# Down projections of a decoder block: seven products in place of eight for part of the sum

## What was changed

For pairs 1, 2 and 3 of the output tiles, the first eight hidden tiles are no longer taken by plain units. Per pair, seven products of four tiles each take their place, with sums of weight quarters and sums of the hidden tiles; pair 0 stays plain. The units are put in a new order: all of pair 0, two units of pair 1, group 1, and so on.

```diff
-DOWN_K = [(0, 8), (8, 7), (15, 7)]
+DOWN = ([(0, e, k0, kt) for k0, kt in ((0, 8), (8, 7), (15, 7)) for e in range(2)]
+        + [(pair, e, k0, kt) for pair in (1, 2, 3) for e in range(2) for k0, kt in ((8, 7), (15, 7))])
+GROUP_AT = {1: 8, 2: 11, 3: 14}
+DOWN_ORDER = (1, 2, 6, 7, 5, 3, 4)
```

TensorE:

```diff
-                with pe.Fori(0, 2) as i:
-                    for j in range(12):
-                        k0, kt = DOWN_K[j % 3]
-                        multiply_unit(u_b + j, 12 * i, o_b + j // 3, 4 * i, kt, ...)
+                def group(pair):
+                    for m in DOWN_ORDER:
+                        hi_w, lo_w = group_weights(u_b, pair, m)
+                        hi, lo = group_operand(m)
+                        pe.wait_ge(product_split.sem, product_split.at(group_count(n, pair, m)))
...
+                        for k in range(QUART):
+                            for i, (wt, v) in enumerate(((hi_w, hi), (hi_w, lo), (lo_w, hi))):
+                                mm = nc.tensor.matmul(ps[:, bank, 0:HALF], wt[:, k, :], v[:, k, :], ...)
+                        mm.then_inc(product_done.sem, 1)
+                for i in range(8):
+                    plain(i)
+                group(1)
+                for i in range(8, 11):
+                    plain(i)
+                group(2)
+                for i in range(11, 14):
+                    plain(i)
+                group(3)
+                for i in range(14, DOWN_UNITS):
+                    plain(i)
```

ScalarE, in the down projections:

```diff
+                def high_quarter(pair, m):
...
+                    if m in (5, 3, 4):
+                        done(pair, {5: 1, 3: 2, 4: 6}[m])
+                    else:
+                        act.wait_ge(unit_done, SPLITS + u_b + GROUP_AT[pair] - (2 if m in (1, 7) else 1) + 1)
+                    nc.scalar.activation(group_weights(u_b, pair, m)[0], group_quarter(m), ACT.Copy
+                                         ).then_inc(product_hi.sem, 1)
...
+                high(1)
+                high_sum(7)
+                high(2)
+                high_sum(6)
+                high_sum(4)
+                high(3)
+                high_sum(5)
+                for i in range(4, 8):
+                    high(i)
+                group(1)
```

VectorE, the sums of hidden tiles (each 128x1040) and the order of work; `low(i)` splits unit i, `low_sum` makes the low part of a sum, `take` adds an output tile to x, `next_xg` makes `xg`:

```diff
+                low(1)
...
+                nc.vector.tensor_tensor(t4, part(1, 1, 0), part(1, 1, 1), ALU.add)
+                link(nc.vector.tensor_tensor(group_t1, part(0, 1, 0), part(0, 1, 1), ALU.add))
+                summed(nc.vector.tensor_tensor(t3, t4, group_t1, ALU.subtract))
...
+                link(nc.vector.tensor_tensor(group_t1, group_t1, part(0, 0, 0), ALU.subtract))
+                low(2)
+                summed(nc.vector.tensor_tensor(group_t1, group_t1, part(0, 0, 1), ALU.subtract))
...
+                summed(nc.vector.tensor_tensor(t2, t4, group_t1, ALU.subtract))
...
+                link(nc.vector.tensor_tensor(t4, part(1, 0, 0), t2, ALU.subtract))
+                summed(nc.vector.tensor_tensor(t4, t4, part(1, 0, 1), ALU.add))
+                low_sum(7, 1)
+                low(3)
+                low_sum(6, 2)
+                low_sum(4, 3)
+                low_sum(5, 4)
+                low(4)
+                low(5)
+                low(6)
...
+                take(0, 0)
+                low(7)
+                take(0, 1)
+                group(1)
+                low(8)
+                take(1, 0)
...
+                group(3)
+                low(14)
+                low(15)
+                if n == 1:
+                    for c in range(3):
+                        next_xg(c)
+                low(16)
+                if n == 1:
+                    for c in range(3, 6):
+                        next_xg(c)
+                low(17)
+                take(3, 0)
+                if n == 1:
+                    next_xg(6)
+                    rest_unit(U_DT, 0, DT)
+                take(3, 1)
+                if n == 1:
+                    next_xg(7)
```

VectorE within a group makes the four sums of weight quarters, splits the seven quarters and adds four partial results to x. The first pair of the gate and up products, on ScalarE, with the matching low parts on VectorE:

```diff
                 keep_p1(0)
+                high_product(n, u_a, 3)
                 high_hidden(3)
-                high_product(n, u_a, 3)
-                high_operand(n, 3)
-                high_operand(n, 4)
                 for k in range(PRODUCTS + 3):
...
                     if 0 < k < PRODUCTS - 3:
                         high_product(n, u_a, k + 3)
+                    if k in (2, 3):
+                        high_operand(n, k + 1)
...
-                    if k in (2, 3):
-                        low_operand(n, k + 1)
+                    if k in (3, 4):
+                        low_operand(n, k)
```

More of the change, by code:

```diff
@@ L114, in place, with down_position, group_position @@
             3: 7 * pair + 5 + late, 4: 7 * pair + 6 + late}[m]
+def down_position(i):
+    return i + 4 * sum(i >= at for at in GROUP_AT.values())
+def group_position(pair):
+    return GROUP_AT[pair] + 4 * (pair - 1)
 PRODUCT = {place(pair, m): (pair, m) for pair in range(PAIRS) for m in range(1, 8)}
@@ L321, in half_of @@
         def half_of(u0):
-            return (u0 + (u0 >= U_FFN1B) + (u0 >= U_FFN2B)) % SPLITS
+            for begin in (U_FFN1B, U_FFN2B):
+                if begin <= u0 < begin + DOWN_UNITS:
+                    return (begin + (begin == U_FFN1B) + down_position(u0 - begin)) % SPLITS
+            return (u0 + (u0 >= U_FFN1B)) % SPLITS
         def high(u0):
@@ L630, in product_bank, with part_of, at_xg, hidden @@
             return ((6, 2, 3), (4, 5, 7))[pair % 2][n]
+        def part_of(v, at, n):
+            return v[:, :, :].rearrange("p k t -> p (k t)")[:, at:at + n]
+        sums_at, tail_at = QUART * HALF, 3 * QUART * HALF
+        group_t = [[part_of(v, sums_at * c, sums_at).rearrange("p (k t) -> p k t", k=QUART) for v in (xg_hi, xg_lo)]
+                   for c in range(3)]
+        def at_xg(name, shape, which, at):
+            return nc.alloc_sbuf_tensor_at(name, shape, F32, offset=arena_at + ARENA + 4 * (DT * T * which + at))
+        group_made = [at_xg(f"group_made{c}", [P, QUART, HALF], 1, sums_at * c) for c in range(3)]
+        group_t1 = at_xg("group_t1", [P, QUART, HALF], 0, tail_at)[:, :, :]
+        group_raw = [at_xg(f"group_raw{e}", [P, DT, P], e, tail_at) for e in range(2)]
+        group_s3 = silu[:, 0:QUART * P].rearrange("p (k m) -> p k m", k=QUART)
+        def hidden(second, h, low):
+            return hid[:, QUART * second:QUART * second + QUART, low, HALF * h:HALF * h + HALF]
+        def group_operand(m):
+            if m in (6, 7, 4):
+                return group_t[(6, 7, 4).index(m)]
+            second, h = {1: (0, 0), 5: (0, 1), 2: (1, 0), 3: (1, 1)}[m]
+            return hidden(second, h, 0), hidden(second, h, 1)
+        def group_operand_made(m):
+            return group_t1 if m == 5 else group_made[(6, 7, 4).index(m)][:, :, :]
+        def group_quarter(m):
+            if m == 7:
+                return group_s3
+            e, second = {1: (0, 0), 6: (0, 0), 2: (0, 1), 3: (0, 1), 5: (1, 0), 4: (1, 1)}[m]
+            return group_raw[e][:, QUART * second:QUART * second + QUART, :]
+        def group_weights(u_b, pair, m):
+            n = DOWN_ORDER.index(m) + 1
+            r, at = (half_of(u_b) + group_position(pair) + n // 2) % SPLITS, QUART * (n % 2)
+            return w_hi[:, r, at:at + QUART, :], w_lo[:, r, at:at + QUART, :]
+        def group_count(n, pair, m):
+            return PER_BLOCK * (n - 1) + PRODUCTS + 7 * (pair - 1) + DOWN_ORDER.index(m) + 1
+        def down_bank(pair, e):
+            return 2 if e else 6 * (pair % 2)
+        def group_keep(m):
+            return rstd[:, 0:HALF] if m == 1 else rstd[:, HALF:T]
         def p6_keep(pair):
@@ L679, in _, with load_group @@
                 sp.sem_inc(kept, 16)
+            def load_group(n, wd, pair):
+                for e in range(2):
+                    sp.dma_start(group_raw[e][:, :, :], wd[:, 2 * pair + e, 0:DT, :]).then_inc(group_landed, 16)
             def ffn_loads(n, u_a, u_b):
@@ L684, in ffn_loads @@
                     load_unit(u_a + j, 0, (wg, wu)[j % 2][:, j // 2, :, :], DT)
-                first = PRODUCTS * (n - 1)
+                first = PER_BLOCK * (n - 1)
                 for pair in range(PAIRS):
@@ L700, in ffn_loads @@
                     sp.dma_start(x[:, k, :], (ins["x_t"] if n == 1 else x_kept)[:, k, :]).then_inc(x_again, 16)
-                for j in range(4):
-                    sp.wait_ge(product_split.sem, product_split.at(first + place(PAIRS - 2 + j // 2, 4) + 1))
-                    k0, kt = DOWN_K[j % 3]
[L704 to L708, removed]
-                    for j in range(12):
-                        k0, kt = DOWN_K[j % 3]
-                        load_unit(u_b + j, 12 * i, wd[:, ds(i * 4 + j // 3, 1), k0:k0 + kt, :].rearrange("p o k m -> p (o k) m"), kt)
+                for i, (pair, e, k0, kt) in enumerate(DOWN):
+                    if i == 9:
+                        sp.wait_ge(operand_split.sem, operand_split.at(OPERANDS_PER_BLOCK * n))
+                        load_group(n, wd, 1)
```

(166 more changed lines are left out.)

131 lines of the change are left out of this document (100 added, 31 removed).

## What the kernel has to compute

```python
def swiglu(x, w_gate, w_up, w_down):
    return (jax.nn.silu(x @ w_gate) * (x @ w_up)) @ w_down

def block(x, lp, past):
    x = x + 0.5 * swiglu(rmsnorm(x, lp["ffn1_norm"]), lp["ffn1_w_gate"], lp["ffn1_w_up"], lp["ffn1_w_down"])
    m, new_state = mix_layer(rmsnorm(x, lp["mix_norm"]), lp, past)   # attention, SSD, short conv: untouched here
    x = x + m
    x = x + 0.5 * swiglu(rmsnorm(x, lp["ffn2_norm"]), lp["ffn2_w_gate"], lp["ffn2_w_up"], lp["ffn2_w_down"])
    return x, new_state
```

## Baseline

| what | value |
|---|---|
| median of 3 runs | 1374.96 us (1373.78 to 1376.32) |
| profiled execution: its own time | 1376.55 us |
| its span in the trace | 1374.8 us |
| TensorE busy | 1357.2 us, 99% of the span, 11,252 matmuls |
| VectorE busy | 956.4 us, 70% |
| ScalarE busy | 641.9 us, 47% |
| chain that ended last | TensorE 81%, VectorE 9%, ScalarE 3% |
| TensorE's granted clock | 0.999 of full speed |

### Profiler output for the unedited kernel

The page is one execution under the profiler, slowest core; times in us unless marked ns, Lnnn a source line. Parts: engine busy times, 40 slices in busy tenths (PEclk is TensorE's granted clock), DMA queues, the critical chain, the costliest instruction groups (busy, mean ns, idle before and its releaser), DMA issues.

```text
span 1374.8 us, 28345 instructions
## 1 busy us (share of the span) xinstructions
PE 1357.2 (99%) x11252; PEld 1330.7 (97%) x11252; DVE 956.4 (70%) x1398; ACT 641.9 (47%) x1101; POOL 180.5 (13%) x196
## 2 busy tenths in 40 slices
PE   9999999999999999999999999999999999999999
PEld 8999999999999999999998899999999999999999
DVE  7999998333356657475787999775567998993332
ACT  6556666222344535362232887543244666662211
POOL 1000000011100000007700110110120000003553
PEclk9999999999999999999999999999999999999999
DMA  5232234433432213328946665655342223246774
GB/s 187 93 115 102 93 123 133 124 100 106 121 93 62 92 47 106 97 82 307 350 159 207 188 191 155 199 171 184 122 127 91 93 94 122 93 145 202 213 213 148
DMA packets 73473, 194.21 MB, mean 141 GB/s; under 512 B 8496, under 2 KB 18192, under 8 KB 73248
## 3 DMA queue, kind: packets, MB, share of 16 engines
q1 hardware_dynamic: 60352, 155.82, 34.9%
q0 software_dynamic: 9568, 30.69, 8.1%
q10 hardware_dynamic: 3456, 6.39, 1.2%
HBM read 166.68 MB, written 19.90 MB: 136 GB/s over the span
## 4 chain that ended last, share of the span: by engine, by line
PE 81%; DVE 9%; ACT 3%; issue 3%; DMA 2%; SPq 1%; DVEq 0%; ACTq 0%
PE ps L551 50%; PE ps L2292 25%; PE ps L2563 3%; DVE w_lo L523 1%; DMA stage<-in_w_in 1%; DVE spl L1648 1%; PE ps L2339 1%; SPq L731 1%; PE ps L2368 1%; DMA gates_kept<-prod 1%; SPq L733 1%; PE ps L2533 1%; DVE spl_lo L1655 0%; PE ps L2537 0%; ACT lg L1047 0%
## 5 line engine op out<-in xcount | busy, mean ns | idle before, releaser
L523 DVE TENSOR_TENSOR w_lo<-stage,w_hi 128x1024 fp32r<-128x1024 f32 (+1 forms) x155 | 201.1, 1297 | 165.5 <-ACT w_hi L518 164.4
L518 ACT ACTIVATE w_hi<-stage 128x1024 fp32r<-128x1024 f32 (+1 forms) x155 | 160.1, 1035 | 312.1 <-PE ps L551 239.9
L551 PE MATMUL ps<-xg_hi,w_hi 128*128 128x260 f32 x1360 | 280.8, 288 | 2.1 <-DVE w_lo L523 0.9
L551 PE MATMUL ps<-xg_hi,w_lo 128*128 128x260 f32 x1360 | 274.9, 284 | 0.0
L551 PE MATMUL ps<-xg_lo,w_hi 128*128 128x260 f32 x1360 | 274.6, 284 | 0.0
L551 PE MATMUL ps<-hid,w_hi 128*128 128x260 f32 x1408 | 225.9, 283 | 0.0
L551 PEld LDWEIGHTS ps<-xg_hi,w_hi 128*128 128x128 f32 x1360 | 210.5, 190 | 9.9 <-issue 5.9
L551 PEld LDWEIGHTS ps<-xg_lo,w_hi 128*128 128x128 f32 x1360 | 210.8, 190 | 0.0
L551 PEld LDWEIGHTS ps<-xg_hi,w_lo 128*128 128x128 f32 x1360 | 210.7, 189 | 0.0
L551 PEld LDWEIGHTS ps<-hid,w_hi 128*128 128x128 f32 x1408 | 192.8, 188 | 0.0
L2292 PE MATMUL ps<-xg_hi,w_hi 128*128 128x260 f32 x576 | 164.1, 285 | 5.4 <-DVE w_lo L1335 2.5
(11 more groups left out here) (366 smaller groups left out, 2155.7 us busy)
## 6 DMA issues: line engine op xcount, KB each, us to landing
stage<-in_w_in SPq DMA_DIRECT2D x69, 512.0 KB, 4.9
stage<-in_ffn_w_gate SPq DMA_DIRECT2D x31, 512.0 KB, 4.1
stage<-in_ffn_w_up SPq DMA_DIRECT2D x31, 512.0 KB, 3.8
stage<-in_ffn_w_down SPq DMA_DIRECT2D x32, 448.0 KB, 3.5
stage<-in_ffn_w_down SPq DMA_DIRECT2D x16, 512.0 KB, 3.7
pages<-in_cache_sb_k SPq DMA_DIRECT2D x32, 256.0 KB, 4.3
pages<-in_cache_sb_v SPq DMA_DIRECT2D x32, 256.0 KB, 3.4
gates<-gates_kept POOLq DMA_DIRECT2D x24, 260.0 KB, 3.7
```

The lines of the kernel that those rows point to most:

```text
L518: nc.scalar.activation(high(u0)[:, 0:kt, :], stage[:, s, 0:kt, :], ACT.Copy).then_inc(hi_ready, 1)
L523: nc.vector.tensor_tensor(low(u0)[:, 0:kt, :], stage[:, s, 0:kt, :], high(u0)[:, 0:kt, :].bitcast(F32), ALU.subtract).then_inc(unit_split, 1)
L551: mm = nc.tensor.matmul(out[:, h, :], wt[:, k, :], v[:, h * HALF:(h + 1) * HALF], start=start and k == 0 and n == 0, stop=stop and k == kt ...
```

## Timing with the edit

Slower: a run takes 0.84% more time than it did.

The changed kernel takes 1387.84 us (1387.28 to 1388.18, 4 runs) where the kernel before took 1375.64 us: a ratio of 1.0084, 95% interval 1.007 to 1.0098. It is slower by 12 us, with 72 matmuls fewer.

A forecast was written before the change was run, and what follows sets the result against it. TensorE was taken to bound the kernel in the down projections. The terms 8.6 + 4 - 4.6 - 1.5 gave 6.5 us gained, so 1368.3 us, range 1362.5 to 1372.5.

The forecast's parts named there:

- 72 matmuls at 0.1197 us give 8.6 us back: Down projections: 12 matmuls saved in each of three pairs of two FFN blocks, all on the path, 8.6 us gained.
- ScalarE's new order in the first pair gives 4 us back: First pair of the gate and up products: weights rounded first give some 2 us back per block, 4 us in all.
- pricing VectorE's new work as if it ran alone: Start of the down projections: eight sums and four low parts on VectorE, counted at some 1.2 us each.
- The stall at the fourth unit: Down projections: fourth unit's split ends near 261.5, wanted near 259.2; about 2.3 us a block, 4.6 us in all.
- the next xg fits under the last four units: End of the down projection: making the next xg was taken to fit there, with no wait entered in the sum.
- The term of 1.5 us at the group starts: Group starts: second product waits for a rounding and a split behind the first; 0.25 us six times, 1.5 us.
- The rival that was named: VectorE late to each group, six starts cost some 2.8 us each, about 1384 us; chance 0.04 for slower by over 0.2%.

## Afterwards

### Why the prediction was wrong

**The main cause.** The seven products took 72 matmuls off TensorE and gave VectorE some 36 us more in the first down projection (45.6 to 82.0 us busy) and 45 us more, part of it stretching, in the second (39.2 to 84.5): sums, low parts and partial results to add, in the same queue as the splits of the weights that TensorE waits for. That work came too late for two reasons that feed each other: it stood ahead of splits that were soon due, and GpSimd's elementwise work (sums of squares in the first block, products for the late SSD states in the second) stretched it. Together they cost 23.8 us, the difference between the changed kernel (1387.84 us) and the same kernel with VectorE's work spread out and GpSimd's elementwise work cut to a few columns (1364.08 us). Either remedy alone gives most of it. With the sums of the hidden tiles spread over the first six units and xg made two tiles at a time the kernel took 1371.29 us, 16.5 us less; with GpSimd's work cut alone it took 1371.82 us, 16.0 us less. The two overlap because a VectorE with slack does not mind being stretched: in the new order single sums still took 1.96 us, and yet TensorE no longer waited at the fourth unit of weights.

**What was right in size.** *72 matmuls at 0.1197 us give 8.6 us back.* With all of VectorE's lateness away, the kernel with the seven products took 1364.08 us, 6.5 us less than the old down projections with the same first pair (1370.6 us). GpSimd's work was cut in the first of these two and not in the second, but there TensorE was busy throughout both down projections, so the cut had nothing to give in them. The traces agree: each down projection became 3.4 us shorter from first to last start (126.3 to 122.9 us and 126.2 to 122.8). That is the 8.6 us less about 0.35 us for each of the six groups (10.4 us where their 84 matmuls need 10.05), at whose start the second product waits for a rounding and a split (predicted 0.25 us). *ScalarE's new order in the first pair gives 4 us back.* Alone it gave 4.7 us (1375.34 to 1370.6 us).

**The step that failed: pricing VectorE's new work as if it ran alone.** The forecast set 6.1 us of new waits against the gains: 4.6 us ahead of the fourth unit of weights of the two down projections, 1.5 us at the starts of the groups (a group is the seven products of one pair), and nothing for the next xg, the scaled input of the projection that follows. In the traces the two down projections grew from 126.3 us each to 132.9 and 135.6 us from first to last start, although 8.6 us of matmuls had gone: 24.5 us of new waits. The three terms below measured 10.5, 7.3 and 5.8 us, 23.6 us of these. With GpSimd's elementwise work cut and nothing else changed the kernel took 1371.82 us, inside the predicted range of 1362.5 to 1372.5 us: the sum was within 3.5 us for a VectorE that GpSimd does not stretch.

The prediction took some 1.2 us for a sum from a stretch in which GpSimd did nothing. That holds for the sums of the first block. In the second, three of the eight sums took 1.96 us and one of the four low parts took 2.07, since GpSimd was multiplying the late SSD states at the same time. The stall at the fourth unit was forecast at 2.3 us in each block; it was 2.43 us in the first and 4.58 us in the second. The kernel before already showed the effect, with slack around it (its VectorE timeline, second down projection):

```profile
1336.08 2.86 DVE L523 TENSOR_TENSOR w_lo<-stage,w_hi 128x1024 fp32r<-128x1024 f32 x1 [4.05 <-ACT w_hi L518]
```

A split that takes 1.23 us elsewhere took 2.86 us here, and cost nothing: VectorE had been idle for 4.05 us before it, and TensorE waited for no split in that whole stretch. An instruction's longest duration in the stretch that the work is moved to, not its usual one, was the row to read.

The Trainium skill, page "SBUF — State Buffer", section "Who interferes with whom", says that a VectorE instruction with two SBUF inputs contends with a GpSimd instruction that reads SBUF, and that contention between the two is an exclusive lock. This case's trace agrees as to the contention: sums with two SBUF inputs took 1.96 us beside GpSimd's products at 1.92 us, and 1.24 us where GpSimd's work is cut. The equal distance of the starts on both engines, 2.0 us, fits a lock but does not prove one.

**The term put at nothing: "the next xg fits under the last four units".** Idle times of 0.46 and 3.58 us appeared there. Three xg tiles in a row were put between two splits, and GpSimd's sums of squares, which follow each tile, stretched low parts from 0.76 to 2.08 us; ScalarE's rounding waited in line behind squares that waited for xg. Either change removed it: with xg made two tiles at a time, or with GpSimd's work cut, the first down projection went from 132.9 to 127.1 us from first to last start, 5.8 us less.

**The term of 1.5 us at the group starts held, nearly, only where GpSimd was quiet.** The groups took 10.3 to 10.5 us in the first block, near the 10.05 us of their 84 matmuls, but 12.8, 11.7 and 11.9 us in the second, where VectorE's queue ran late through the splits and the four additions to x. Over the six groups that is 7.3 us more than their matmuls need. More than half of the excess in the second block lay at the ends of the groups, where TensorE waited 1.77, 0.54 and 1.18 us for the split of the next plain unit. With GpSimd's work cut the three groups of the second block took 10.4, 10.5 and 10.4 us.

**A cost that was not in the sum: the clock behind a stall.** After the idle 2.43 and 4.58 us TensorE's granted clock read 0.71 and 0.57 for some 5 us, between its levels of 2.4 and 1.2 GHz, and by the matmuls counted there 1.4 and 2.1 us were lost. So the stalls at the fourth unit, forecast at 4.6 us in all, cost about 10.5 us; spreading the sums alone gave 10.3 us back (1377.55 us).

**The rival that was named** (VectorE comes late to each group, six starts cost 2.8 us each, 1384 us) had the right engine and the right sign. That its time came near the measured 1387.84 us is chance: it put the lateness at the starts of all six groups, while the first block's groups were nearly on time and most of the loss lay elsewhere. Its chance of 4% was far too low for a change that doubles VectorE's work in a stretch where that engine feeds TensorE.

The forecast time of 1368.3 us was also taken off the 1374.8 us of the trace's span; from the median of 1374.96 us the same sum gives 1368.5 us. Nothing hangs on it.

### What to carry to other kernels

A change that buys TensorE time with work on VectorE has to be priced on VectorE, in the stretch where it lands: list what stands ahead of each split that TensorE waits for, and count it at the durations that VectorE shows while GpSimd runs. Spread such work thinly; here the same instructions with at most three sums between two splits, and at most two xg tiles, were worth 16.5 us. Then ask whether the change still pays: so spread, the kernel took 1371.29 us, no less than the 1370.6 us of the first pair's new order without the seven products. Their 6.5 us showed only with GpSimd's work cut to a few columns, which leaves out results that the kernel has to deliver. And when a change bundles a good part with a bad one, measure the parts: the first pair's order alone was worth 4.7 us and was hidden in a loss of 12 us.

### What the hardware showed that was not expected

VectorE and GpSimd stretch each other well beyond a few per cent: a 1.24 us sum became 1.96 us and a 0.76 us low part 2.08 us, which is about its own time and the 1.32 us of GpSimd's sum beside it; GpSimd's product took 1.92 us and not the 1.04 us that it takes elsewhere in the same stage. And one stall costs more than itself, by an amount that its length does not settle: 4.58 us of idle TensorE was followed by 5.2 us at a granted clock of 0.57, but in the run with xg made two tiles at a time 4.59 us at the same place was followed by 5.05 us at 0.66.
